# Bias tables of the near attention tiles: TensorE matmuls replaced by VectorE additions in PSUM

### What is the reference?

```python
rb = rel_bias.reshape(G, Hg, N_BUCKETS)       # t5_bucket is 31 for every distance of 113 and more
# per block of 128 queries; _c compressed keys, _s selected blocks of 64, _w the last 512 positions
s_s = einsum(q, kb) * SCALE + rb[..., t5_bucket(dist_s)]      # top 16 blocks, dist >= 0
p_s = softmax(where(valid_s, s_s, NEG))
s_w = einsum(q, kwb) * SCALE + rb[..., t5_bucket(dist_w)]
valid_w = (dist_w >= 0) & (dist_w < WINDOW) & (kpos >= 0)
p_w = softmax(where(valid_w, s_w, NEG))
o = gate0 * (p_c @ v_c) + gate1 * (p_s @ v_s) + gate2 * (p_w @ v_w)
```

### What was edited?

The table matmuls and the function that lists them are gone. For each near tile VectorE adds the table to the scores in their PSUM bank (`tb`), and the exponential, listed one tile later, waits for that. For the window's farthest tile a multiplication of P by a triangle of ones and zeros (`tw`) follows the exponential. Tables TD and TS1 were stored with their rows reversed, for a matmul with a reversed identity; four matmuls and four copies now reverse them once at the start (`flip`, `flipped`). The order of the tiles in a unit changes so that near tiles don't follow one another, PV comes 3, 4 (near) or 5 (far) tiles later, and the transposition of y moves in block 0. TD and TS1 are float16, TW4 and PT bfloat16.

```diff
     j = np.arange(128)[None, :]
-    c["c_tw4"] = np.where(p > j, 0.0, -8.0 * BIG).astype(np.float32)
+    c["c_tw4"] = np.where(p > j, 1.0, 0.0).astype(np.float32)
     n = np.arange(256)[:, None]
...
 def win_tiles(c):
-    return [kt for kt in range(c - 4, c + 1) if kt >= 0]
+    return [kt for kt in (c - 1, c - 3, c, c - 4, c - 2) if kt >= 0]
 def sel_tiles(c):
-    return [kt for kt in (c - 1, c) if kt >= 0] + list(range(0, c - 1))
+    rest = list(range(0, c - 1))
+    return [kt for kt in rest[0:1] + [c - 1] + rest[1:2] + [c] + rest[2:] if kt >= 0]
...
         G[104 + 16 * i][1].append(("tabl", i))
-    G[224][1].extend([("tabs",), ("qf", 0)])
+    G[224][1].append(("tabs",))
+    for g in range(2):
+        G[228 + 4 * g][1].extend([("flip", g, ti) for ti in range(2)])
+        G[230 + 4 * g][1].extend([("flipped", g, ti) for ti in range(2)])
+    G[236][1].append(("qf", 0))
     return G
...
-    def __init__(self, c, g, kind, keys, first, last):
-        self.c, self.g, self.kind, self.keys, self.first, self.last = c, g, kind, keys, first, last
+    def __init__(self, c, g, kind, keys):
+        self.c, self.g, self.kind, self.keys = c, g, kind, keys
+        self.first = self.last = False
+
+    def near(self):
+        return self.kind != "c" and self.c - self.keys < 2
+
+    def far(self):
+        return self.kind == "w" and self.c - self.keys == 4
...
     lag = []
+    held = []
+    weighed = {}
+
+    def turned_after(step):
+
+        if b == 0 and step[0] == "yb2" and step[1] % 4 and step[2] == 0:
+            return [("ytr", step[1] - 1), ("yc", step[1] - 1), step]
+        return [step]
+
     units = [(4 * b + i // 2, i % 2) for i in range(8)]
         while waiting and (piece is None or piece in waiting):
-            G.append((0, [waiting.pop(0)]))
+            G.append((0, turned_after(waiting.pop(0))))
+
+    def held_back():
+        while held:
+            G[-1][1].append(("ex", held.pop(0)))
         u = (tile.c, tile.g)
-        if tile.first:
-            opened.append(({"c": "oce", "w": "wtmp", "s": "stmp"}[tile.kind],) + u)
+        if t in held:
+            held_back()
+        if u + (tile.kind,) not in weighed:
+            weighed[u + (tile.kind,)] = 0
+            tile.first = True
+            opened.append(u + (tile.kind,))
             if len(opened) > 2:
-                settle(opened[-3])
+                old = opened[-3]
+                for due in sorted(lag):
+                    if (TILES[due[1]].c, TILES[due[1]].g, TILES[due[1]].kind) == old:
+                        lag.remove(due)
+                        weigh(due[1])
+                settle(({"c": "oce", "w": "wtmp", "s": "stmp"}[old[2]],) + old[0:2])
+        weighed[u + (tile.kind,)] += 1
+        tile.last = weighed[u + (tile.kind,)] == len({"c": cmp_tiles, "w": win_tiles, "s": sel_tiles}[tile.kind](tile.c))
         G.append((0.4, [("pv", t)]))
...
             if waiting:
-                G[-1][1].append(waiting.pop(0))
-        if len(lag) == 3:
-            weigh(lag.pop(0))
-        G[-1][1].append(("ex", t))
-        lag.append(t)
+                G[-1][1].extend(turned_after(waiting.pop(0)))
+        if TILES[t].near():
+            G[-1][1].append(("tb", t))
+        for due in sorted(lag):
+            if due[0] <= t and due in lag:
+                lag.remove(due)
+                weigh(due[1])
+        if TILES[t].near():
+            held_back()
+            held.append(t)
+        else:
+            G[-1][1].append(("ex", t))
+            if TILES[t].far():
+                G[-1][1].append(("tw", t))
+            held_back()
+        lag.append((t + (5 if TILES[t].far() else 4 if TILES[t].near() else 3), t))
         cmps, wins = cmp_tiles(c), win_tiles(c)
-        return ([(c, g, "c", nt, i == 0, i == len(cmps) - 1) for i, nt in enumerate(cmps)]
-                + [(c, g, "w", kt, i == 0, i == len(wins) - 1) for i, kt in enumerate(wins)])
+        return [(c, g, "c", nt) for nt in cmps] + [(c, g, "w", kt) for kt in wins]
         sels = sel_tiles(c)
-        return [(c, g, "s", kt, i == 0, i == len(sels) - 1) for i, kt in enumerate(sels)]
+        return [(c, g, "s", kt) for kt in sels]
             return
-        while any((TILES[t].c, TILES[t].g, TILES[t].kind) == (*u, "c") for t in lag):
-            weigh(lag.pop(0))
+        for due in sorted(lag):
+            if due in lag and (TILES[due[1]].c, TILES[due[1]].g, TILES[due[1]].kind) == (*u, "c"):
+                lag.remove(due)
+                weigh(due[1])
         settle(("ns",) + u)
...
             tile(*what)
-        if i >= 2 and i % 2 == 0:
+        if b and i >= 2 and i % 2 == 0:
             settle(("yb2",) + units[i - 1])
...
             tile(*what)
-    while lag:
-        weigh(lag.pop(0))
+    for due in sorted(lag):
+        if due in lag:
+            lag.remove(due)
+            weigh(due[1])
     settle()
...
             A = spread_tokens(ffn_groups(FFN_IN_X[7]), 7)
+            A[73][1].remove(("act", FFN_IN_X[7], 8))
+            A[72][1].append(("act", FFN_IN_X[7], 8))
             rest = A[72:242] + [(0, [("dr", FFN_IN_X[7], 5)])]
...
 TILE_AT = {t: i for i, t in enumerate(TILE_ORDER)}
-LAST_OF = {(t.c, t.g, t.kind): i for i, t in enumerate(TILES) if t.last}
+LAST_OF = {(t.c, t.g, t.kind): i for i, t in enumerate(TILES)}
...
-    def bias_tables(tile):
-
-
-
-        g = tile.g
-        if tile.kind == "c":
-            return []
-        if tile.keys == tile.c:
-            return [(turned[:, :], TD[:, g, :, :])]
-        if tile.keys == tile.c - 1:
-            return [(turned[:, :], TS1[:, g, :, 0:112])]
-        if tile.kind == "w" and tile.keys == tile.c - 4:
-            return [(ident[:, :], TW4[:, :].unsqueeze(1).to_broadcast([128, 4, 128]))]
-        return []
-
     bank_of = {}
...
             turn["M"] = 0
+            turn["S"] = 1
...
             pe.matmul(psb[bank_of["tab"]][0:8, :], lhsT=rbx, rhs=ohs, start=True, stop=True).then_inc(*S["tabmm"].up())
+
+        def flip(g, ti):
+            claim(("flip", g, ti), 6 + ti, "tabs", g, ti, "turned")
+            q.wait_ge(*S["tabs"].at(g, ti))
+            q.wait_ge(*S["cpl"].all())
+            pe.matmul(psb[6 + ti][:, :], lhsT=turned[:, :], rhs=(TD, TS1)[ti][:, g, :, :].rearrange("p h q -> p (h q)"),
+                      start=True, stop=True).then_inc(*S["tabmm"].up(g, ti))
...
                     lhsT = KW[g][:, 128 * kw:128 * kw + 128]
-            tabs = bias_tables(tile)
-            mm = pe.matmul(bank[:, :], lhsT=lhsT, rhs=rhs, start=True, stop=not tabs)
-            for ti, (rows, table) in enumerate(tabs):
-                mm = pe.matmul(bank[:, :].rearrange("p (h q) -> p h q", h=4)[:, :, 0:table.shape[2]], lhsT=rows, rhs=table, start=False, stop=ti == len(tabs) - 1)
-            mm.then_inc(*S["sc"].up(t))
+            pe.matmul(bank[:, :], lhsT=lhsT, rhs=rhs, start=True, stop=True).then_inc(*S["sc"].up(t))
...
             bank = psb[bank_of[use]]
-            q.wait_ge(*S["ex"].at(t))
+            q.wait_ge(*S["tw" if tile.far() else "ex"].at(t))
             for h in range(4):
...
         def ex(t):
-            q.wait_ge(*S["sc"].at(t))
+            q.wait_ge(*S["tb" if TILES[t].near() else "sc"].at(t))
             act.activation(out=PT[t % 6][:, :], in_=psb[bank_of["sc", t]][:, :], func=AF.Exp, scale=0.125).then_inc(*S["ex"].up(t))
...
                                        op0=ALU.mult, op1=ALU.add).then_inc(*S["tabs"].up(g, 2))
+
+        def flipped(g, ti):
+            q.wait_ge(*S["tabmm"].at(g, ti))
+            v.tensor_copy(out=(TD, TS1)[ti][:, g, :, :].rearrange("p h q -> p (h q)"), in_=psb[6 + ti][:, :]).then_inc(*S["tabs"].up(g, ti, "turned"))
+
+        def tb(t):
+            tile = TILES[t]
+            q.wait_ge(*S["sc"].at(t))
+            bank = psb[bank_of["sc", t]][:, :].rearrange("p (h q) -> p h q", h=4)
+            if tile.keys < tile.c:
+                bank = bank[:, :, 0:112]
+            v.tensor_tensor(out=bank, in0=bank, in1=(TS1[:, tile.g, :, 0:112] if tile.keys < tile.c else TD[:, tile.g, :, :]),
+                            op=ALU.add).then_inc(*S["tb"].up(t))
+
+        def tw(t):
+            q.wait_ge(*S["cpl"].all())
+            q.wait_ge(*S["ex"].at(t))
+            P = PT[t % 6][:].rearrange("p (h q) -> p h q", h=4)
+            v.tensor_tensor(out=P, in0=P, in1=TW4[:, :].unsqueeze(1).to_broadcast([128, 4, 128]), op=ALU.mult).then_inc(*S["tw"].up(t))
```

More of the change, by code:

```diff
@@ L174 @@
     "cw hg ctail kc kc32 kcs kbd kln kex kct vm vc "
-    "sc ex oce pvc pvw pvs lmax lrec imp max1 mrep max2 ns coef yb0 nst qm wrec wcoef wtmp yb1 srec scoef stmp yb2 ytr yc "
+    "sc tb ex tw oce pvc pvw pvs lmax lrec imp max1 mrep max2 ns coef yb0 nst qm wrec wcoef wtmp yb1 srec scoef stmp yb2 ytr yc "
     "om oa"
@@ L1134, in om @@
             mm.then_inc(*S["om"].up(b, d))
-        walk(dict(beside=beside, tab=tab, sum0=sum0, ones=ones, gate=gate, up=up, dn=dn, pj=pj, bd=bd, pvt=pv_tokens, pv=pv, pr=pr, gmm=gmm, cw=cw, kc=kc,
```

(3 more changed lines are left out.)

### What did one profiled run look like?

The page is one execution under the profiler, slowest core; times in us unless marked ns, Lnnn a source line. Parts: engine busy times, 40 slices in busy tenths (PEclk is TensorE's granted clock), DMA queues, the critical chain, the costliest instruction groups (busy, mean ns, idle before and its releaser), DMA issues.

```text
span 2965.2 us, 57947 instructions; the slowest of 8 cores (2920.9 to 2965.2 us)
## 1 busy us (share of the span) xinstructions
PE 2832.2 (96%) x18612; PEld 1403.1 (47%) x18982; DVE 1420.1 (48%) x3018; ACT 1523.3 (51%) x2796; POOL 293.4 (10%) x531
## 2 busy tenths in 40 slices
PE   5998999899999999999999999999999999999997
PEld 2344444354445544455445554455544555445543
DVE  3334553445445553554635446454363543643253
ACT  2115442355326652466525764267752688569831
POOL 3332323212111100001000010000100000000000
PEclk9999999999999999999999999999999999999999
DMA  8999889988578745435453354433445323431254
GB/s 157 174 181 185 169 175 164 174 169 232 129 161 181 177 133 166 148 97 154 152 169 106 88 162 151 158 97 84 143 159 164 97 79 108 149 97 56 72 170 128
DMA packets 218989, 423.54 MB, mean 143 GB/s; under 512 B 28803, under 2 KB 50179, under 8 KB 216748
## 3 DMA queue, kind: packets, MB, share of 16 engines
q1 hardware_dynamic: 159468, 286.86, 33.0%
q0 software_dynamic: 56208, 130.71, 23.8%
q10 hardware_dynamic: 3024, 2.25, 0.4%
HBM read 464.86 MB, written 60.36 MB: 177 GB/s over the span
## 4 chain that ended last, share of the span: by engine, by line
PE 83%; DMA 8%; DVE 4%; issue 3%; ACT 1%; POOL 0%; DVEq 0%; ACTq 0%; SPq 0%; POOLq 0%; another core or an unknown queue 0%
PE psb L949 19%; PE psb L925 18%; PE psb L936 18%; PE psb L1080 10%; PE psb L1107 6%; PE psb L1133 3%; PE psb L963 3%; DMA W<-wu 2%; PE psb L1082 2%; PE psb L979 2%; DMA scr_wu<-W 1%; DMA W<-scr_wu 1%; PE psb L987 1%; DMA W<-scr_w 1%; DVE rstd L1415 1%
## 5 line engine op out<-in xcount | busy, mean ns | idle before, releaser
L1313 ACT ACTIVATE PT<-psb 128x512 bf16<-128x512 f32 x1452 | 819.3, 601 | 395.7 <-PE psb L1080 300.9
L925 PE MATMUL psb<-hF,W 128*128 128x512 bf16 x2576 | 697.4, 381 | 15.4 <-DMA W<-scr_wg 6.3
L936 PE MATMUL psb<-hF,W 128*128 128x512 bf16 x2548 | 688.8, 380 | 8.7 <-DVE th L1436 1.5
L949 PE MATMUL psb<-actT,W 128*128 128x512 bf16 x2560 | 641.1, 379 | 11.3 <-DMA W<-wd 5.0
L1436 DVE SCALAR_TENSOR_TENSOR th<-th,psb 128x512 f32<-128x512 f32 x352 | 241.8, 687 | 574.1 <-ACT th L1215 573.5
L1215 ACT ACTIVATE th<-psb 128x512 f32<-128x512 f32 x352 | 210.0, 597 | 564.1 <-PE psb L925 557.1
L1080 PE MATMUL psb<-QS,KS 128*128 128x512 bf16 x996 | 373.5, 380 | 0.6
L1107 PEld LDWEIGHTS psb<-Vs,PT 128*128 128x128 bf16 x4224 | 263.6, 98 | 231.2 <-issue 5.4
L936 PEld LDWEIGHTS psb<-hF,W 128*128 128x128 bf16 x2640 | 242.3, 98 | 240.7 <-issue 8.2
L925 PEld LDWEIGHTS psb<-hF,W 128*128 128x128 bf16 x2640 | 239.8, 98 | 240.8 <-issue 18.4
L949 PEld LDWEIGHTS psb<-actT,W 128*128 128x128 bf16 x2640 | 239.1, 98 | 242.1 <-issue 12.9
(11 more groups left out here) (195 smaller groups left out, 2606.3 us busy)
## 6 DMA issues: line engine op xcount, KB each, us to landing
W<-scr_wg SPq DMA_DIRECT2D x282, 256.0 KB, 3.0
W<-scr_wu SPq DMA_DIRECT2D x282, 256.0 KB, 3.1
W<-scr_wd SPq DMA_DIRECT2D x200, 256.0 KB, 3.1
W<-scr_wd SPq DMA_DIRECT2D x100, 192.0 KB, 3.0
W<-scr_wfm SPq DMA_DIRECT2D x72, 256.0 KB, 5.2
W<-wd POOLq DMA_DIRECT2D x56, 256.0 KB, 7.1
W<-scr_w SPq DMA_DIRECT2D x56, 256.0 KB, 5.0
outT<-xb POOLq DMA_DIRECT2D x56, 256.0 KB, 3.8
```

The costliest lines, as they stand in the source:

```text
L925: mm = pe.matmul(psb[bank_of["gate", n, f]][:, :], lhsT=wt[:, k, :], rhs=norm_source(ni)[:, k, :], start=k == 0, stop=k == 7)
L936: mm = pe.matmul(psb[bank_of["up", n, f]][:, :], lhsT=wt[:, k, :], rhs=norm_source(ni)[:, k, :], start=k == 0, stop=k == 7)
L949: mm = pe.matmul(psb[bank_of["dn", n, d]][:, :], lhsT=wt[:, f - 8 * s, :], rhs=acts(n, f), start=f == 0, stop=f == NF - 1)
L1313: act.activation(out=PT[t % 6][:, :], in_=psb[bank_of["sc", t]][:, :], func=AF.Exp, scale=0.125).then_inc(*S["ex"].up(t))
```

### How long did it take before?

| what | us |
|---|---|
| median of 3 runs, lowest, highest | 3410.8, 2965.03, 3480.68 |
| the profiled execution's own time | 2966.7 |
| its span on the slowest core | 2965.2 |
| spans of the eight cores | 2920.9 to 2965.2 |
| TensorE busy | 2832.2 (96%) |
| VectorE busy | 1420.1 (48%) |
| ScalarE busy | 1523.3 (51%) |
| the exponentials of 1452 tiles on ScalarE | 819.3 |
| chain of waits that ended last | TensorE 83%, DMA 8%, VectorE 4%, issue 3% |

### What happened to the run time?

The edit cost 0.77% of the run time.

| | before | after |
|---|---|---|
| times, us | 2964.2 to 2965.0 | 2981.0 to 2990.3, the profiled execution 2988.85 |
| ratio | 1 | 1.0077, interval 1.0056 to 1.0098 |
| profiled execution's span, us | 2965.2 | 2987.3 |
| spans of the eight cores, us | 2920.9 to 2965.2 | 2946.8 to 2987.3 |
| TensorE busy, us | 2832.2 | 2790.2 |

The changed kernel is slower by 0.8%, some 23 us, though TensorE has 308 table matmuls less and only the four that reverse the tables more. Part of the executions ran a die (cores 0 to 3 or 4 to 7) at a lower granted clock; times, medians and ratios here leave those out, by which the kernel in the new order without additions has a single time, and its stages are read on core 6, of a die at full clock.

A forecast was written before the change was run, and what follows sets the result against it. The prediction took TensorE to bound the kernel where the change acts. From 2965 us it took 63 us for the table matmuls and added 1 for reversing tables and 10 for hold-ups: 2913 us, range 2892 to 2950.

The forecast's parts named there:

- the removed matmuls are worth 63 us: On TensorE in attention: removing 308 table matmuls, priced by start-to-start distance, shortens the span almost in full, 63 us.
- At most 212 us of new VectorE work: On VectorE, over the attention of eight blocks: 308 additions and multiplications at 0.687 us each, at most 212 us.
- 0.04 us a tile, 10 us: Allowance for additions delaying PSUM banks and FFN steps in VectorE's in-order queue, with VectorE at about 56%: 10 us.
- The mechanism: In VectorE's queue: an addition waiting for its score matmul holds back FFN steps; score banks are held 0.7 us longer at least.
- The dense last block costs little: In the last block four score banks cover the delay less, but near tiles are rare there; within the 10 us allowance.
- 11 more: Added to the span: 1 us for four matmuls reversing the tables, 10 us allowed for hold-ups by VectorE instructions.
- held likeliest: Whole kernel: a time within 2% of the kernel before, chance 0.61.
- The way named for the other side: Each VectorE instruction fully before TensorE: 212 us back against 63, about 3115 us; slower by over 2% had chance 0.06.

### Why was the prediction wrong?

The profiled execution of the kernel took 2989 us, and the kernel's ratio to the one before is 1.0077; 2913 us was forecast, with a range of 2892 to 2950.

**Main cause.** The 252 bias additions and 56 multiplications by the triangle, 308 new instructions in VectorE's in-order queue, hold back what frees PSUM banks, and TensorE stands still for it. That costs some 64 us and so takes about the whole gain of the removed matmuls, 57 us, away; the new order of the tiles, which came with the change, costs some 16 us on top, and the kernel ends 23 us slower. The runs show it two ways. In the old order of the tiles the kernel takes 2918.3 us with the tables left out and 3018.7 us with them added by VectorE: 100 us, where the tables by matmul had cost 57. In the changed kernel's own order, leaving the VectorE instructions out brings the time to 2927.4 us, in one execution, 0.986 of the kernel before. Beside the ratios 1.0077 of the changed kernel and 0.9807 of the old order without tables that makes 64 us for the instructions and 16 for the order with its delays, both within some 10 us, by which executions of one kernel differ. The held-up time says the same. It is what an attention stage lasts beyond what its matmuls need at 0.215 us for 512 columns, summed over blocks 2 to 7 on one core, and it went from 32.7 to 103.8 us where 49.1 us of matmuls were removed: 48.1 us of the 71.1 come with the VectorE instructions, 17.1 with the order, and 5.9 as soon as the tables are left out.

**TensorE bounds the kernel, and the removed matmuls are worth 63 us.** Right. With them left out and nothing else touched the kernel was faster by 57 us (51 to 64), and TensorE stayed 96% busy. The price by the distance from one matmul to the next, 0.215 us for 512 columns, was the right one; by the busy time of the three groups of table matmuls it would have been 114 us. The Trainium skill, TensorE: Matmul & The Clock Gate, section "Wait — 56ns, not 53.3ns?", gives 215.7 ns from start to start at 512 columns, and the trace agrees.

**At most 212 us of new VectorE work.** Right: 191 us. The additions took 695 and 629 ns as priced from the nearest row, the multiplication only 424.

**VectorE at 56% "stays far from full", so 0.04 us a tile, 10 us.** This is the step that failed. VectorE came to 53% busy, no more than forecast, and the hold-ups that its new instructions bring are 48 us in the new order and 82 us in the old (up to 7 of these by a lower granted clock), in six of the eight blocks alone, in place of 10. The share is an average, and what counts is how long the queue is when an addition's scores are ready. At one place in block 6 VectorE worked almost without a gap for three microseconds, on an earlier addition, an FFN result, the top-k chain and a norm: an addition whose scores were there at 2458.9 us began at 2461.75, and the score matmul that needed the bank came after 1.30 us of idle TensorE. Where nothing waits, a tile of the dense blocks takes TensorE 0.77 us (two FFN matmuls, a score matmul, four PV matmuls), so with four score banks in turn a bank may be away for four tiles, 3.1 us from the start of its score matmul. This one was away for 4.6 us. The delay also goes on to work that has nothing to do with scores: with the additions TensorE waits on one core 9.9 in place of 2.9 us for the drain of the window's PV sum, and 8.0 in place of 0.6 us for the FFN's products. The mechanism had been named; the allowance for it was guessed beside an average share, which can't give it. Shortening the instructions from 191 to 69 us in total took 30 of the 48 us away and left 18, so both their duration and the extra step through a second queue count.

**The dense last block costs little because near tiles are rare there.** Wrong, and the wrong way round. Block 7 had the largest rise, from 6.6 to 25.3 us held up, and block 2 one of 8.7 us. Each of blocks 2 to 7 has the same number of near tiles. That the four score banks have less slack where score tiles lie denser fits this, but no run varied the density alone; about 8 us of block 7's rise and 2 us of block 2's are there without the VectorE instructions.

**The new order was given no price.** It has one: with the tables back on TensorE the new order alone was 1.0035 times as long as the kernel before (1.0019 to 1.0052), some 10 us. With no tables at all 55.7 us are held up in it, 17 more than in the old order without them. That it is used in the changed kernel still pays, as a whole: the additions in the old order gave a ratio of 1.0149, in the new one 1.0077. Within it the exponential of a near tile, listed one tile later than its addition, is what pays, since without that the ratio is 1.0201, above the old order's.

**The sum.** 63 us less and 11 more were forecast, 2913 us; 57 to 63 less and 80 to 87 more came, 2989 us. The failed term is the 10 us for what the VectorE instructions hold up, which came to some 64; the order, which had no term, was another 16. The time stayed within 2% of the kernel before, as held likeliest, but on the slower side and outside the range. The way named for the other side, every instruction fully before TensorE (212 us, 3115 us), did not come about: the old order has 100 us for 308 instructions, 0.33 us each.

**What stays open.** Which part of the new order (places of the near tiles, later PV products) costs the 16 us was not run apart. The near additions and the far multiplication were not run apart, and no other place in the list was tried for the additions, nor a change of what stands before them in VectorE's queue. The duration of the instructions and the extra step through VectorE's queue are not fully apart either, since the shortened instructions still last 0.2 us. The time of the new order without the VectorE instructions is a single one.

### What carries over to other kernels?

Work moved from a full engine to one that is half idle can cost far more than its share of busy time says, by its latency in that engine's queue: look in the timeline at how far behind the queue is when the new step's input is ready, and compare that with the slack of the buffers it stands in (their number times the distance of their users). A step put between a matmul and the reader that frees its bank also delays everything that is listed behind it on that engine, so price it at every bank which that engine frees. Before building such a move, the kernel with the old work simply left out gives the most there is to win, here 57 us, and so what the new path may cost.

### What did the runs show of the hardware?

- VectorE's multiplication of a bfloat16 128x512 tile in SBUF by a broadcast bfloat16 table took 424 ns, the addition of a float16 table to a float32 PSUM bank of the same size 695 ns. The Trainium skill, VectorE: DVE Perf Modes, section "The perf-mode tier table (the rule you actually need)", has a two-input operation at double rate for bfloat16 in SBUF and at single rate with PSUM; the two rows here agree in kind, the second taking 1.64 times as long as the first.
- An addition on 64 elements a partition took 230 ns and one on 512 took 695 ns: cutting the columns to an eighth leaves a third of the time.
- TensorE's granted clock fell where its waits were long. From 2500 us on one core it was 1.00 before the change, with TensorE busy for 264.30 of 270 us, and 0.97 with the additions and no exponential held back, with 325.80 of 350 us busy. There it was at 1.2 GHz for 27.3 us of the attention stages, in six stretches that each began around a wait of 1.7 to 3.0 us.
